# Who adds up the value rows beside the output and query projections: TensorE alone, or VectorE every second one

## The chip, the cores and the metric

The kernel runs on one core of a Trainium2 chip. The metric is the device time of one launch in microseconds (us). Of the kernel before, three runs took 4568.17 to 4576.38 us, with a median of 4569.91 us. The execution that was profiled took 4575.6 us, of which 4573.8 us lie between its first and its last instruction (its span).

## The reference, cut to what matters

The model is two layers deep and works on two groups of tokens with the same weights: 128 context tokens and 512 latent tokens, each a vector of 1024 numbers in float32. Each layer has a token mixer (one input projection, three kinds of bidirectional scans, a head-wise norm, an output projection) and then a channel mixer of experts, named PEER. It is the channel mixer, and what runs beside it, that the change touches:

```python
def _peer(u, wq, keys, pu, pv):
    ...
    q = (xt @ wq).reshape(t, PEER_HEADS, 2, PEER_DK // 2)
    s = jnp.einsum('thpk,pnk->thpn', q, keys).astype(jnp.float32)
    top_s, top_i = lax.top_k(s, PEER_TOPK)
    ...
        act = jax.nn.gelu(jnp.einsum('thkd,td->thk', jnp.take(pu, ib, axis=0), xb), approximate=False) * gb
        return jnp.einsum('thk,thkd->td', act, jnp.take(pv, ib, axis=0))
```

Every token picks 8 x 16 = 128 of 16384 experts. An expert has a row `pu` of 1024 numbers, whose product with the token gives one activation, and a row `pv` of 1024 numbers, its value row, which is added up with that activation as its weight.

## The kernel before, in words

**Tiles and slots.** The tokens are cut into tiles of 128, one token to a partition: tile 0 is the context, tiles 1 to 4 the latents, in layer 0; tiles 5 to 9 are the same in layer 1. A tile has 128 slots (one expert for each of its tokens) that are worked in 64 pairs. The rows of a slot are fetched by GpSimd with an indirect DMA into one of 8 places of a ring (`ring`, lines 388 and 2209 to 2231): `pu` and `pv` in one transfer of 128 x 8 KB in most tiles, in two transfers of 128 x 4 KB in tiles 0, 4 and 5 and in the first four pairs behind each of them (`apart`, line 173, and `halved`, line 210). GpSimd asks for slot N when slot N - 8 is done (`slot_done`, line 2198).

**What a pair costs each engine.** VectorE multiplies and adds up the 1024 products of a slot in one instruction, the dot (line 1488). ScalarE takes the gelu of the two dots (line 1752). VectorE multiplies them with the gates (`weigh`, line 1459). ScalarE then makes a diagonal 128 x 128 matrix of each weight (line 1746), and TensorE multiplies this matrix with the slot's value row and adds the result up in two banks of PSUM over the whole tile (line 2105; 128x512 twice, each in two passes, so four records a slot). For some slots VectorE adds the value row up itself, into `ACC` in SBUF: weight times row plus sum (line 1474; the first of a tile is a plain product, line 1471). At the tile's end the banks are taken out, with `ACC` added if the tile has any slot summed by VectorE (`shared`, line 250; the tail, lines 1493 to 1518, of which line 1507 runs for such tiles alone), and the tail goes on to the norm and the result.

**Which slots VectorE sums.** `summed_by_vector` (line 238) decides it by what the mixer does beside the pair, which `work_beside` (line 223) reads out of the order of work: all slots beside an input projection ("ip"), and every second slot beside a scan ("sc"), in tiles 0, 4 and 5 alone. That makes 176 of the 1280 slots: 72 in tile 0, 40 in tile 4, 64 in tile 5.

**The order of work.** Every engine walks the same written-out list, `ORDER` (line 130). It holds the mixer's steps of the groups (their ticks, line 70) and, spread between them, the pairs of experts. While the pairs of tiles 1, 2, 3, 6, 7 and 8 are worked, the mixer beside them is that of the next tile after its scans: the head norm, the output projection (`out0` to `out3`, 32 matmul records of line 2050), gating and two layer norms on VectorE (`g0` to `u2c`), the transposes of the result, the query projection (`q0` to `q7`, 128 records of line 2079) and its scores (line 2063), and then the picking of the best 16 on VectorE (`h0.0` onward, lines 1385 to 1389). Tiles 0, 4 and 5 have the next group's input projection and scans beside them, and then the same mixer work for one tile.

In pair g of such a list, VectorE does this, in order: the weigh of an earlier pair, the sums of value rows that fall to it, the two dots of pair g. In most tiles the weigh and the value sums are those of the pair just before; in tiles 0, 4 and 5 the weigh is two pairs late and the value sums are four pairs late (`VALUE_AT`, line 191). TensorE does the matmuls of a value row in the same place of the list.

Of the kernel before, what the change touches and what calls it, by code (L numbers as in the profile page):

```python
# [39 lines left out]
PAIRS = SLOTS // 2  # L40
# [17 lines left out]
MIX = ("ld", "y0", "y1", "y2", "y3", "sq", "hr", "hrr", "yn1", "yn2", "yt", "out0", "out1", "out2", "out3",  # L58
       "g0", "g1", "r1", "sta", "x1a", "x1b", "x1c", "stb", "u2a", "u2b", "u2c", "ut",
       *(f"q{h}" for h in range(8)), "sca", "scb", *(f"h{b}.{k}" for b in range(4) for k in range(5)),  # L60
       "tf", "can", *(f"p{b}.{k}" for b in range(2) for k in range(5)),
       "ba0", "oh0", "oi0", "oj0", "ba1", "oh1", "oi1", "oj1", "ix", "sma", "smd")


def halves(r, j):
# [4 lines left out]
def tick_table():  # L70

    ticks = []
    for r, (l, tiles) in enumerate(GROUPS):
        n = len(tiles)
        ticks.append((("ip", r, "go"), 0.1))
        for i in range(n):
            ticks.append((("ip", r, f"x{i}"), 6.0))
        late = []
        beside = {3: ["smt"], 4: ["gb"], 5: ["zz", "cv0"], 6: ["cv1", "cv2"], 7: ["cv3", "cv4"], 8: ["cv5"]}
        for j in range(NBLK):  # L80
            for h in halves(r, j):
                ticks.append((("ip", r, f"b{j}.{h}"), (7.0 if n > 1 else 3.5 if BLOCKS[j] not in FEAT else 1.8) if j else 3.5))
                for e in late:
                    ticks.append((("ip", r, e), 0.3))
                late = [f"e{j}.{h}"]
            for e in beside.get(j + 1, ()):
                ticks.append((("ip", r, e), 2.0))
        for e in late:
            ticks.append((("ip", r, e), 0.3))
        ticks.append((("ip", r, "met"), 0.1))  # L90
        ticks.append((("sc", r, "go"), 3.0))
        for k in range(n):
            for name in SCAN:
                ticks.append((("sc", l * TILES + tiles[k], name), 2.3))
        ticks.append((("sc", r, "met"), 0.1))
        ticks.append((("mx", r, "go"), 1.0))
        for s in tiles:
            for name in MIX:
                w = 2.5 if name in ("can", "oh0", "oh1", "oi0", "oi1", "oj0", "oj1") else 6.0 if name == "ld" else \
                    3.5 if name.startswith("out") else 1.3  # L100
                ticks.append((("mx", l * TILES + s, name), w))
        ticks.append((("mx", r, "met"), 0.1))
    return ticks


TICKS = tick_table()
# [116 lines left out]
def work_beside():  # L223


    beside, now = {}, ""
    for ev in ORDER:
        if ev[0] == "m":
            now = TICKS[ev[1]][0][0]
        elif ev[0] == "e" and ev[1] < DEPTH * TILES:  # L230
            beside[ev[1] * PAIRS + ev[2]] = now if ev[1] in (0, 4, 5) else ""
    return beside


BESIDE = work_beside()


def summed_by_vector(N):


    beside = BESIDE[N // 2]
    return beside == "ip" or (beside == "sc" and N % 2 == 1)


ON_DVE = [0]
for _n in range(DEPTH * TILES * SLOTS):
    ON_DVE.append(ON_DVE[-1] + summed_by_vector(_n))
# [99 lines left out]
def build(nc, io):  # L347
# [4 lines left out]
    with ctx:  # L352
# [657 lines left out]
        def _(ve):  # L1010
# [450 lines left out]
            def value_sums(G):  # L1461
                it = G // PAIRS
                for N in (2 * G, 2 * G + 1):
                    if summed_by_vector(N):
                        n = N % SLOTS
                        v, w = ring[:, n % RING, D:2 * D], AW[:, n % 16:n % 16 + 1]
                        ve.wait_ge(e_aw, G + 1)
                        if halved(N):
                            ve.wait_ge(e_gatv[n % RING], value_loads(N))
                        if by_vector(N) - 1 == by_vector(it * SLOTS - 1):  # L1470
                            v_.tensor_scalar(ACC, v, w, None, ALU.mult).then_inc(e_vd, 1)
                        else:
                            ve.wait_ge(e_vd, by_vector(N) - 1)
                            v_.scalar_tensor_tensor(ACC, v, w, ACC, ALU.mult, ALU.add).then_inc(e_vd, 1)  # L1474
# [66 lines left out]
        def _(ae):  # L1541
# [196 lines left out]
            def diag(G):  # L1738
                ae.wait_ge(e_aw, G + 1)
                for N in (2 * G, 2 * G + 1):  # L1740
                    if summed_by_vector(N):
                        continue
                    q = by_tensor(N) - 1
                    if q >= DIAGS:
                        ae.wait_ge(e_v, q - DIAGS + 1)
                    a_.activation(DG[:, q % DIAGS * P:(q % DIAGS + 1) * P], ident, ACT.Copy,  # L1746
                                  scale=AW[:, N % 16:N % 16 + 1]).then_inc(e_dg, 1)
# [619 lines left out]
```

## Time and profile before

| | us |
|---|---|
| median of three runs | 4569.91 |
| the profiled execution | 4575.6 |
| its span | 4573.8 |
| TensorE busy with matmuls | 3472.4 |
| VectorE busy | 3106.9 |
| GpSimd busy | 2091.7 |
| ScalarE busy | 1091.9 |

The mean granted TensorE clock is 0.889 of full speed, and the DMA queues moved 1609.52 MB, at a mean of 352 GB/s. A busy time is a sum over the span: it says which engine works most, not which one the others wait for in a given stretch. For that, the stretches are read one by one.

### The profile page before, as it was taken

Reading aid. Unit: us, or ns where it says so; the run is one execution under the profiler, and the core shown is the slowest. Engines: PE = TensorE matmul, PEld = TensorE weight load, DVE = VectorE, ACT = ScalarE, POOL = GpSimd, SP = SyncE. Lnnn points to the kernel's source line nnn. Section 1 sums busy time; section 2 is a strip of 40 time slices with the busy share of each in tenths; the row PEclk is TensorE's granted clock in tenths of the full one; section 3 lists DMA queues with packets and bytes.
Section 4 is the critical chain, followed back from the end, with each engine's and each line's share of the span. In section 5 each row is a group of like instructions: output and inputs, shape, how many; then the busy total and the mean of one; then the engine's idle time right before and its main releaser. Section 6 shows DMA issues by size and latency. Waiting matters only on the chain.

```text
span 4573.8 us, 39780 instructions
## 1 busy us (share of the span) xinstructions
PE 3472.4 (76%) x11372; PEld 1840.9 (40%) x11372; DVE 3106.9 (68%) x7047; ACT 1091.9 (24%) x2759; POOL 2091.7 (46%) x1816
## 2 busy tenths in 40 slices
PE   6647978667878878875677698857887787787776
PEld 4323766323433433434442267633343343343322
DVE  1467688676776776777667576957578578568555
ACT  1102344112122122123321133511222222222211
POOL 0015656353444343456657464634444344344443
PEclk8768978879999999997788897878899999999999
DMA  7968967889999999999899896676999999999998
GB/s 273 381 227 301 364 218 238 312 298 397 387 415 405 387 414 402 388 408 406 302 364 348 306 374 234 217 295 221 408 382 412 406 383 411 407 378 417 422 421 348
DMA packets 351100, 1609.52 MB, mean 352 GB/s; under 512 B 48624, under 2 KB 89968, under 8 KB 221856
## 3 DMA queue, kind: packets, MB, share of 16 engines
q0 software_dynamic: 241920, 1342.28, 74.6%
q1 hardware_dynamic: 108864, 264.59, 15.5%
q8 instruction: 91, 1.49, 0.1%
q14 instruction: 129, 1.06, 0.1%
q10 hardware_dynamic: 96, 0.10, 0.0%
HBM read 1569.62 MB, written 37.20 MB: 351 GB/s over the span
## 4 chain that ended last, share of the span: by engine, by line
PE 33%; DVE 27%; DMA 25%; issue 7%; POOL 3%; SPq 2%; ACT 2%; DVEq 0%; ACTq 0%; POOLq 0%
DMA big<-in_experts,big 19%; PE bank L2105 13%; DVE big L1488 9%; PE bank L1853 4%; PE bank L1848 3%; PE bank L2079 3%; PE bank L2050 3%; POOL big L2225 2%; DVE big L1474 2%; DVE big L1387 1%; DVE big L1389 1%; DVE big L1386 1%; DVE big L1388 1%; DMA big<-in_gnorm_w 1%; ACT big L1746 1%
## 5 line engine op out<-in xcount | busy, mean ns | idle before, releaser
L2105 PE MATMUL bank<-big 128*128 128x512 f32 x4416 | 2168.2, 640 | 609.2 <-ACT big L1746 570.6
L1488 DVE CUSTOM_DVE_ANT_0 big<-big 128x1024 f32<-128x1024 f32 x1280 | 1548.6, 1230 | 537.8 <-DMA big<-in_experts,big 481.5
L2225 POOL DMA_INDIRECT big<-in_experts,big x880 | 1001.4, 1138 | 1348.4 <-PE bank L2105 1226.6
L2105 PEld LDWEIGHTS bank<-big 128*128 128x128 f32 x4416 | 864.6, 204 | 1842.6 <-issue 1072.4
L2231 POOL DMA_INDIRECT big<-in_peer_v,big x400 | 495.1, 1238 | 420.2 <-PE bank L2105 203.4
L2222 POOL DMA_INDIRECT big<-in_peer_u,big x400 | 467.8, 1169 | 405.7 <-issue 277.0
L1746 ACT ACTIVATE big<-big 128x128 f32<-128x128 f32 x1104 | 389.1, 395 | 828.7 <-DVE big L1459 713.3
L1752 ACT ACTIVATE big<-big 128x2 f32<-128x2 f32 x640 | 129.9, 204 | 1409.2 <-DVE big L1488 1392.3
L1809 PE MATMUL bank<-big 128*128 128x128 f32 x240 | 46.0, 355 | 259.5 <-DVE big L1051 136.2
L1474 DVE SCALAR_TENSOR_TENSOR big<-big 128x1024 f32<-128x1024 f32 x173 | 222.2, 1284 | 9.4 <-DVE big L1459 0.3
L1853 PE MATMUL bank<-big 128*128 128x256 f32 x960 | 215.6, 385 | 12.8 <-DMA big<-in_w_in 6.6
L1848 PE MATMUL bank<-big 128*128 128x128 f32 (+1 forms) x768 | 219.3, 447 | 2.5 <-DMA big<-in_w_in 2.5
L1459 DVE TENSOR_TENSOR big<-big 128x2 f32<-128x2 f32 x640 | 104.4, 163 | 158.2 <-ACT big L1752 125.9
L1853 PEld LDWEIGHTS bank<-big 128*128 128x128 f32 x960 | 183.8, 193 | 42.6 <-DMA big<-in_w_in 9.2
L2079 PEld LDWEIGHTS bank<-big 128*128 128x128 f32 x1280 | 155.8, 198 | 22.6 <-issue 17.2
L1848 PEld LDWEIGHTS bank<-big 128*128 128x128 f32 x768 | 121.3, 200 | 97.9 <-issue 95.2
L2079 PE MATMUL bank<-big 128*128 128x128 f32 x1280 | 156.8, 281 | 3.8 <-DVE big L1401 3.8
L2050 PE MATMUL bank<-big 128*128 128x512 f32 x320 | 150.7, 619 | 3.9 <-DVE big L1348 3.9
L1809 PEld LDWEIGHTS bank<-big 128*128 128x128 f32 x240 | 38.1, 185 | 280.1 <-DVE big L1051 97.4
L1752 ACT ACT_TABLE_LOAD x109 | 139.8, 1283 | 13.0 <-SPq L414 10.4
L1488 DVE DVE_READ_ACCUMULATOR2_ANT big<- 128x1 f32 x1280 | 105.2, 82 | 0.0
L1802 PE MATMUL bank<-big 128*32 128x512 f32 x384 | 63.9, 800 | 46.8 <-DMA big<-in_w_ada 38.8
(245 smaller groups left out, 3038.6 us busy)
## 6 DMA issues: line engine op xcount, KB each, us to landing
big<-in_w_ada SPq DMA_DIRECT2D x24, 2048.0 KB, 12.9
big<-in_w_in SPq DMA_DIRECT2D x48, 1024.0 KB, 8.5
big<-modd SPq DMA_DIRECT2D x34, 512.0 KB, 21.6
big<-in_w_out SPq DMA_DIRECT2D x16, 1024.0 KB, 17.2
big<-in_peer_wq SPq DMA_DIRECT2D x16, 1024.0 KB, 26.8
big<-in_experts,big POOLq DMA_INDIRECT x880, 10.7
y_d<-big SPq DMA_DIRECT2D x20, 512.0 KB, 7.3
big<-y_d SPq DMA_DIRECT2D x20, 512.0 KB, 11.1
```

What stands on the lines that cost most here:

```text
L1474: v_.scalar_tensor_tensor(ACC, v, w, ACC, ALU.mult, ALU.add).then_inc(e_vd, 1)
L1488: v_.tensor_tensor_reduce(ring[:, j, 0:D], ring[:, j, 0:D], EU[it % 2], 1.0, 0.0, ALU.mult, ALU.add, DOT[:, n % 16:n % 16 + 1]).then_inc(e ...
L1746: a_.activation(DG[:, q % DIAGS * P:(q % DIAGS + 1) * P], ident, ACT.Copy, scale=AW[:, N % 16:N % 16 + 1]).then_inc(e_dg, 1)
L1752: a_.activation(AG[:, c], DOT[:, c], ACT.Gelu).then_inc(e_ge, 1)
L1848: i = mm(out[:, 0:n * P], w[:, k, h * P:(h + 1) * P], UT[:, k, 0:n * P], start=(k == 0), stop=(k == KC - 1))
L1853: i = mm(out[:, 256 * (q % 2):256 * (q % 2) + 256], UT[:, k, q * P:(q + 1) * P], w[:, k, :], start=(k == 0), stop=(k == KC - 1))
L2050: i = mm(ps[2 + h][:, :], YT[:, k * P:(k + 1) * P], wo[k // 2][:, k % 2, 512 * h:512 * h + 512], start=(k == 0), stop=(k == KC - 1))
L2079: i = mm(ps[2 + h // 4][:, h % 4 * P:(h % 4 + 1) * P], wq[h // 2][:, k, h % 2 * P:(h % 2 + 1) * P], U2T[:, k * P:(k + 1) * P], start=(k == ...
L2105: i = mm(ps[4 + h][:, :], DG[:, q % DIAGS * P:(q % DIAGS + 1) * P], ring[:, n % RING, D + 512 * h:D + 512 * h + 512], start=first, stop=last)
L2222: g_.indirect_dma_start(ring[:, n % RING, 0:D], None, io["peer_u"], offset(N)).then_inc(e_gat[n % RING], 16)
L2225: g_.indirect_dma_start(ring[:, n % RING, :], None, io["experts"], offset(N)).then_inc(e_gat[n % RING], 16)
L2231: g_.indirect_dma_start(ring[:, j, D:2 * D], None, io["peer_v"], offset(N)).then_inc(e_gatv[j], 16)
```

## The change

A list `PRODUCTS` names the mixer's steps from `out0` to `q7`. A pair in any tile whose nearest mixer step ahead of it in the list is one of these counts as beside "products", and every second slot of such a pair (the odd one) is summed by VectorE. The rules for input projections and scans stay as they are, for tiles 0, 4 and 5 alone.

```diff
+PRODUCTS = MIX[MIX.index("out0"):MIX.index("sca")]
+
...
-    beside, now = {}, ""
+    beside, now, heavy = {}, "", True
     for ev in ORDER:
         if ev[0] == "m":
-            now = TICKS[ev[1]][0][0]
+            (stage, _, name), _ = TICKS[ev[1]]
+            if stage == "mx":
+                now = "products" if name in PRODUCTS else ""
+            else:
+                now = stage if heavy else ""
         elif ev[0] == "e" and ev[1] < DEPTH * TILES:
-            beside[ev[1] * PAIRS + ev[2]] = now if ev[1] in (0, 4, 5) else ""
+            heavy = ev[1] in (0, 4, 5)
+            beside[ev[1] * PAIRS + ev[2]] = now
...
-    return beside == "ip" or (beside == "sc" and N % 2 == 1)
+    return beside == "ip" or (beside in ("sc", "products") and N % 2 == 1)
```

Followed through the list, the rule takes in pairs 15 to 30 of each of tiles 1, 2, 3, 6, 7 and 8 (16 slots a tile), pairs 47 to 51 of tile 0 (5 slots), pairs 36 to 43 of tile 4 (8 slots) and pairs 49 to 52 of tile 5 (4 slots): 113 slots. No slot goes the other way. VectorE then sums 289 slots and TensorE 991. Tiles 1, 2, 3, 6, 7 and 8 become `shared`, so their tails add `ACC` to the banks and have the one further instruction of line 1507.

## Rows read from the trace of the kernel before

**Rows 1.** The page: busy shares, the chain's shares by engine, two groups of instructions.
```profile
PE 3472.4 (76%) x11372; PEld 1840.9 (40%) x11372; DVE 3106.9 (68%) x7047; ACT 1091.9 (24%) x2759; POOL 2091.7 (46%) x1816
...
PE 33%; DVE 27%; DMA 25%; issue 7%; POOL 3%; SPq 2%; ACT 2%; DVEq 0%; ACTq 0%; POOLq 0%
...
L2105 PE MATMUL bank<-big 128*128 128x512 f32 x4416 | 2168.2, 640 | 609.2 <-ACT big L1746 570.6
L1488 DVE CUSTOM_DVE_ANT_0 big<-big 128x1024 f32<-128x1024 f32 x1280 | 1548.6, 1230 | 537.8 <-DMA big<-in_experts,big 481.5
```
**Rows 2.** Busy times by stretch: tile 2 in five parts, then tile 9.
```profile
core 0: us, PE busy (x) PEld busy (x) DVE busy (x) ACT busy (x) POOL busy (x), PEclk, DMA share, GB/s
1339.80:1425.90 86.10, 62.99 (x125) 25.45 (x124) 54.88 (x97) 19.01 (x50) 33.06 (x29) 0.88 1.01 420
1425.90:1459.90 34.00, 34.00 (x80) 14.95 (x79) 17.10 (x33) 5.51 (x18) 12.67 (x12) 1.00 0.98 380
1459.90:1486.10 26.20, 21.02 (x53) 8.76 (x51) 24.01 (x42) 10.44 (x22) 13.82 (x12) 1.00 1.00 409
1486.10:1537.20 51.10, 48.55 (x215) 30.76 (x216) 29.93 (x91) 10.54 (x33) 16.83 (x17) 1.00 0.93 351
1537.20:1684.40 147.20, 111.34 (x236) 44.17 (x235) 120.00 (x312) 29.69 (x92) 70.67 (x60) 0.97 1.01 414
4260.00:4540.00 280.00, 211.12 (x449) 82.39 (x448) 151.43 (x284) 53.24 (x171) 115.91 (x112) 0.98 1.01 422
```
**Rows 3.** The same view: pairs 15 to 34 of tile 1 and of tile 8.
```profile
1080.80:1192.60 111.80, 103.72 (x347) 54.56 (x346) 70.95 (x164) 26.62 (x72) 44.20 (x41) 1.00 0.95 364
...
3979.60:4090.70 111.10, 103.59 (x347) 54.50 (x346) 70.71 (x164) 26.62 (x72) 44.72 (x41) 1.00 0.94 365
```
**Rows 4.** VectorE in order of time, tile 2: start, length, instruction, [idle before it <-releaser].
```profile
1458.39 1.42 DVE L1355 TENSOR_TENSOR big<-bank,big 128x512 f32<-128x512 f32 x2 [2.99 <-PE bank L2050]
...
1504.46 0.69 DVE L1404 COPY big<-bank 128x512 f32<-128x512 f32 x1 [6.91 <-PE bank L2079]
...
1514.50 0.16 DVE L1459 TENSOR_TENSOR big<-big 128x2 f32<-128x2 f32 x1 [4.14 <-ACT big L1752]
...
1527.99 0.16 DVE L1459 TENSOR_TENSOR big<-big 128x2 f32<-128x2 f32 x1 [1.61 <-ACT big L1752]
```
**Rows 5.** TensorE in order of time, tile 2.
```profile
1427.27 3.60 PE L2050 MATMUL bank<-big 128*128 128x512 f32 x8
1430.70 7.04 PE L2105 MATMUL bank<-big 128*128 128x512 f32 x16
...
1490.24 3.73 PE L2079 MATMUL bank<-big 128*128 128x128 f32 x32
```
**Rows 6.** VectorE in order of time, tile 0: a value row summed by VectorE.
```profile
831.23 0.17 DVE L1459 TENSOR_TENSOR big<-big 128x2 f32<-128x2 f32 x1
831.34 1.29 DVE L1474 SCALAR_TENSOR_TENSOR big<-big 128x1024 f32<-128x1024 f32 x1
832.54 1.22 DVE L1488 CUSTOM_DVE_ANT_0 big<-big 128x1024 f32<-128x1024 f32 x1
```
**Rows 7.** Busy times by stretch: around the query projection of tile 1, beside tile 0.
```profile
856.00:866.00 10.00, 3.67 (x8) 1.44 (x8) 9.00 (x17) 5.30 (x10) 5.86 (x5) 0.93 1.03 409
866.00:875.00 9.00, 5.56 (x25) 5.16 (x26) 5.29 (x8) 1.98 (x6) 2.08 (x2) 0.51 0.56 199
```
**Rows 8.** The same view: picking the best, in tiles 0, 4 and 5.
```profile
890.00:968.00 78.00, 47.14 (x106) 21.35 (x105) 73.13 (x246) 11.15 (x32) 39.56 (x34) 0.80 0.67 227
...
2385.00:2462.00 77.00, 59.85 (x119) 24.84 (x117) 73.62 (x236) 12.03 (x39) 55.88 (x47) 0.87 0.89 324
3098.00:3176.00 78.00, 45.47 (x101) 20.67 (x100) 73.20 (x245) 12.11 (x32) 32.50 (x30) 0.76 0.63 215
```
**Rows 9.** VectorE in order of time, tile 4.
```profile
2371.36 0.69 DVE L1404 COPY big<-bank 128x512 f32<-128x512 f32 x1 [10.77 <-PE bank L2079]
...
2385.05 0.16 DVE L1459 TENSOR_TENSOR big<-big 128x2 f32<-128x2 f32 x1 [3.76 <-ACT big L1752]
```
**Rows 10.** All instructions of line 1507: duration in ns (least, median, most), first and last start.
```profile
L1507 DVE TENSOR_TENSOR big<-big x3: 1216/1220/1221, 1001.4 to 3206.7; 128x1024 f32<-128x1024 f32 x3
```

## The prediction, made before the changed kernel was run

> **What bounds the kernel now.** I read the page first. TensorE is busy 76% and VectorE 68%, and the chain that ended last is split between TensorE, VectorE and the DMAs, 33, 27 and 25% [rows 1]: no engine bounds the whole, so the stretches decide. The windows view gives them. In tile 9, with no mixer beside it, the DMA engines are full at 422 GB/s [rows 2]. A pair moves 2 x 128 x 8 KB = 2.097 MB, so 4.97 us a pair is the floor. In tile 2 the first part (pairs 0 to 14) runs at 420 GB/s and the last (35 to 63) at 414: DMA-bound, and nothing done there by TensorE or VectorE can show. Between them lie pairs 15 to 34, and there the transfers slow down [rows 2]: "out" (pairs 15 to 20) takes 34.0 us at 380 GB/s with TensorE busy 34.0 of 34.0; "norm" (21 to 25) takes 26.2 us at 409 with VectorE busy 24.0; "query" (26 to 34) takes 51.1 us at 351 with TensorE busy 48.6. The stretch is alike in all six such tiles: 111.8 us in the first, 111.1 in the last [rows 3]. What it moves (111.3 us at a mean of 374 GB/s) would take 98.6 us at 422, so 12.7 us a tile is the most that can be had, 76 us in six tiles.
>
> VectorE in order of time shows how TensorE holds the rest up: VectorE waits 2.99 us for the output projection (line 1355), 6.91 us for the fourth query block (line 1404), and 4.14 us and later 1.61 us for a gelu, which stands behind ScalarE's copies of the scores that TensorE has not made yet [rows 4].
>
> **The change part by part.** *Taken from TensorE.* Two slots, 16 records, take 7.04 us with the tail of the last, and 8 records of that shape start 3.43 us before the next block [rows 5]: 1.72 us for a slot at full clock. 113 slots are 194 us of its 2168 us in this line [rows 1], and 452 of the 4416 records. ScalarE makes 113 diagonals fewer; it is idle beside them.
>
> *Added to VectorE.* A sum starts 1.20 us before the dot behind it (831.34 to 832.54) [rows 6]: 1.20 us a slot, 136 us in all. The sum waits for the weigh just before it and for the last sum, both VectorE's own; in tiles 0, 4 and 5 also for the landing of its value row, which was asked for three pairs earlier. Behind it stand the pair's dots, and behind those ScalarE's gelu and GpSimd's gather. On the other side an odd slot is now free 1.3 us after its weigh, not after both matmuls, so GpSimd asks sooner.
>
> *Tiles 1, 2, 3, 6, 7, 8, worked out for tile 2.* "Out": 5 slots off TensorE are 8.6 us; it no longer holds VectorE, the 2.99 us go, and VectorE's added 5 or 6 sums (7.2 us) fit beside 17.1 of 34.0 us busy. What is late next is the landing of the rows. VectorE is 3.0 us early. "Norm": VectorE had no room (24.0 of 26.2). Five sums stand before the end of the second norm: 5 x 1.20 = 6.0 us, less 3.0: the transposes start 3.0 us late, and the dots behind them, with a sixth sum, 4.2 us. "Query": TensorE does three value rows fewer up to the fourth block (5.2 us), so line 1404 comes 5.2 - 3.0 = 2.2 us early, VectorE having used up most of its 6.91 us of waiting. Then one row fewer before the first scores (3.9 early), one before the last query block (5.6), one before the last scores (7.3). VectorE's sums fit into its waits for gelus, 4.14 and 1.61 us among them. The weigh at 1527.99 comes some 7.0 us early if the clock stays.
>
> It may not. In "norm" TensorE now has 6 x 1.72 = 10.3 us of work in some 32 us, about a third; before it had 21.0 of 26.2 at a granted clock of 1.00 [rows 2]. The nearest rows are beside tile 0: busy 3.67 of 10 us, then a granted clock of 0.51 for 9 us when the query projection begins [rows 7]. The 5.56 us busy there would be about 2.8 us at full clock, so 2.8 us are lost, straight on the path to line 1404, and the 7.0 become 4.2 us. I take 4.2, as the row that is like it says: 6 x 4.2 = 25 us gained. Ends: 76 us (above), and a loss of 6 x 4.2 = 25 us, if the lateness of "norm" stays and "query" gives nothing back.
>
> The Trainium skill ("TensorE: Matmul & The Clock Gate", § HAM oscillation) has gaps between matmuls send TensorE back to half its clock, which speaks against taking matmuls away. The rows just named show it (0.93, then 0.51); by the rule each tile loses the 2.8 us, without it the six tiles would give 42 us.
>
> *Tiles 0, 4 and 5: 17 slots.* Their sums come four pairs late, so most fall not beside the products but into the picking of the best, where VectorE is busy 73.1 of 78, 73.6 of 77 and 73.2 of 78 us, with DMAs at 227, 324 and 215 GB/s [rows 8]: VectorE is the bound. Tile 0: four of five sums there, 4.8 us, less one row of TensorE's before the first scores, 1.7: 3.1 us. Tile 5: four sums, 4.8 us. Tile 4: two before the transposes (2.4), three in the picking (3.6), three hidden in waits of 10.77 and 3.76 us [rows 9], less two rows of TensorE's (3.4): 2.6 us. Together 10.5 us lost. Ends: a gain of 5 us, if only TensorE's three rows count, and a loss of 17 x 1.20 = 20 us.
>
> *Tails.* Six instructions of line 1507 more, 1.22 us each [rows 10], at the head of the next tile, where VectorE has 54.9 of 86.1 us and the DMAs bind [rows 2]: nothing; without that cover 7.3 us.
>
> *Sum.* -25 + 10.5 = -14 us on the profiled 4575.6 us (span 4573.8), so 4561.6. That execution was 5.7 us above the median of the runs; a median of 4555 us is what I expect. The ends add up to -81 and +52 us: 4489 to 4622.
>
> **The rivals.** *Full clock* (0.16). If the half value rows, at 1.72 us in each 6 us, keep TensorE's clock up, 42 - 11 = 31 us: 4539. For it: the clock was 1.00 through the whole of "norm" and "query" before. Against: rows 7.
>
> *The DMAs bind anyway* (0.17). The pairs ahead and behind run at 420 and 414 GB/s; if the ring's eight places already carry the transfers over most of the slow part, the six tiles give only what tiles 0, 4 and 5 lose, some 11 us: 4570. For it: "norm" runs at 409. Against: 351 GB/s in "query". The Trainium skill ("Perfetto Trace Analysis", § Roofline) says that a single core is bounded by its 16 DMA engines, at about 435 GB/s. The 422 of tile 9 agrees; the 351 does not reach it, and where it does the change is worth nothing.
>
> *VectorE becomes the bound* (0.15). Place: from the output projection's end to line 1404. Price: 4.2 us a tile as above, if TensorE, at half clock through the whole query projection, saves nothing: 25 + 11 = 36 us, 4606. It decides from the point where the saved 5.2 us before line 1404 are used up by the clock: two stretches like rows 7 do that. For it: VectorE at 92% in "norm". Against: 11 us of VectorE's waits on TensorE behind it.
>
> That the change does not do what it says can't be for the six tiles; for tiles 0, 4 and 5 it is so, and is in the sum.
>
> **How the numbers follow.** The forecast has 0.52. What can be told from no change is 0.2%, 9 us. Faster by more: four fifths of the forecast's 0.52 (its -14 us are 5 us beyond the bound) and the full clock, 0.58. Within: an eighth of the forecast's (0.06) and nearly all of the DMA case, 0.22. Slower: the VectorE case and what is left of those two, 0.20. The range goes from 4522 (the full clock, with 17 us more of the 76 recovered) to 4588 (half of the VectorE case); the forecast's own is 4540 to 4568.
>
> **What would show it.** Right: line 1474 at 280 instructions with line 1471 at 9, line 2105 at 3964 records; in pairs 15 to 34 of the six tiles about 107 us in place of 111.3; no wait left at line 1355; at line 1404 a wait of 1 to 4 us; the granted clock below 1.00 around the transposes; the picking in tiles 0, 4 and 5 3 to 5 us longer. Wrong: line 1404 waiting 6 us or more (TensorE not relieved), "query" still at 51 us, "norm" longer by more than 8 us, or rows landing late in "out" with the DMAs below 400 GB/s.

## The result, and the profile after

The changed kernel took 4550.81 us (median of six runs, 4541.99 to 4556.74) beside 4569.81 us for the kernel before on the same chip (six runs): a ratio of 0.9953, with a 95% interval of 0.994 to 0.9967, so 19 us less. The execution that was profiled took 4549.83 us, of which its span is 4548.0; before, the span was 4573.8. What follows compares these two traces, and all lines of the new kernel stand 7 higher (1355 is now 1362, and so on).

The page first, to be read against [rows 1]: engine totals, the chain's shares, and the groups of the value row on TensorE (line 2112), the dot (1495) and the value row on VectorE (1481).

```profile
PE 3311.0 (73%) x10920; PEld 1750.1 (38%) x10920; DVE 3255.1 (72%) x7166; ACT 1057.8 (23%) x2646; POOL 2145.6 (47%) x1816
...
DVE 31%; PE 28%; DMA 27%; issue 8%; POOL 3%; ACT 2%; SPq 2%; DVEq 0%; ACTq 0%; POOLq 0%
...
L2112 PE MATMUL bank<-big 128*128 128x512 f32 x3964 | 2019.0, 656 | 726.1 <-ACT big L1753 681.4
L1495 DVE CUSTOM_DVE_ANT_0 big<-big 128x1024 f32<-128x1024 f32 x1280 | 1548.0, 1229 | 475.3 <-DMA big<-in_experts,big 421.7
...
L1481 DVE SCALAR_TENSOR_TENSOR big<-big 128x1024 f32<-128x1024 f32 x280 | 360.7, 1288 | 12.5 <-DVE big L1466 0.3
```

452 records have left TensorE's line, and VectorE has become the largest share of the chain, 31% in place of 27%, with TensorE at 28 in place of 33. VectorE is busy 148 us more, TensorE 161 us less, and the whole is 26 us shorter. So nearly all of what was taken from one engine was paid by another, and the stretches must show where the difference came out.

Tile 2, cut at the same pairs as in [rows 2]: pairs 0 to 14, "out" (15 to 20), "norm" (21 to 25), "query" (26 to 34), and the rest.

```profile
1336.70:1423.40 86.70, 61.74 (x125) 24.69 (x124) 56.21 (x97) 19.01 (x50) 31.07 (x29) 0.90 1.01 420
1423.40:1454.40 31.00, 28.09 (x66) 12.05 (x65) 23.84 (x40) 4.35 (x14) 17.81 (x14) 0.99 1.00 405
1454.40:1486.80 32.40, 18.70 (x30) 6.54 (x29) 30.21 (x48) 9.06 (x17) 12.15 (x10) 0.64 0.98 391
1486.80:1529.70 42.90, 39.00 (x191) 25.68 (x190) 36.57 (x97) 8.59 (x25) 20.70 (x17) 1.00 1.00 396
1529.70:1676.70 147.00, 115.30 (x233) 45.83 (x234) 119.93 (x312) 29.68 (x92) 73.40 (x59) 0.93 1.01 410
```

"Out" fell from 34.0 to 31.0 us, "norm" rose from 26.2 to 32.4 with VectorE busy 30.2 of it, and "query" fell from 51.1 to 42.9. The first and the last part, which the DMAs bind, moved by less than 1 us. The granted clock in "norm" is 0.64, where it was 1.00.

VectorE in order of time, tile 2, the places of [rows 4] (start, length, instruction, [idle before it <-releaser]).

```profile
1451.54 1.41 DVE L1362 TENSOR_TENSOR big<-bank,big 128x512 f32<-128x512 f32 x2
...
1484.67 0.69 DVE L1408 COPY big<-bank 128x512 f32<-128x512 f32 x1 [1.28 <-PE bank L1816]
...
1498.70 0.69 DVE L1411 COPY big<-bank 128x512 f32<-128x512 f32 x1 [1.45 <-PE bank L2086]
...
1507.90 0.16 DVE L1466 TENSOR_TENSOR big<-big 128x2 f32<-128x2 f32 x1 [0.27 <-ACT big L1759]
...
1511.36 1.23 DVE L1495 CUSTOM_DVE_ANT_0 big<-big 128x1024 f32<-128x1024 f32 x1 [0.84 <-DMA big<-in_experts,big]
...
1516.32 1.23 DVE L1495 CUSTOM_DVE_ANT_0 big<-big 128x1024 f32<-128x1024 f32 x1 [1.24 <-DMA big<-in_experts,big]
...
1519.93 0.16 DVE L1466 TENSOR_TENSOR big<-big 128x2 f32<-128x2 f32 x1
```

The 2.99 us at the output projection are gone, the 6.91 us at the fourth query block (now line 1411) are 1.45, and no weigh between pairs 26 and 34 waits more than 0.3 us for a gelu. In tile 2 VectorE's waits for gelus in "query" fell from 10.4 to 1.1 us in all. Its waits for the landing of rows are about as long as before (3.0 us, two of them above, where they were 3.3), and they are now the largest that are left there.

To follow the prediction's steps, the starts of six instructions on VectorE were read in each of the six tiles and counted from the first dot of pair 15. Means, in us:

| | before | after | foreseen | measured |
|---|---|---|---|---|
| gating behind the output projection (line 1355) | 32.5 | 28.6 | 3.0 early | 3.9 early |
| copy of the transposes (before: line 1401) | 59.7 | 61.6 | 3.0 late | 1.9 late |
| first dot of pair 26 | 60.5 | 63.7 | 4.2 late | 3.2 late |
| copy of the fourth query block (line 1404) | 78.8 | 76.6 | 2.2 early at full clock, 0.6 late with its price | 2.2 early |
| weigh of pair 32 | 102.3 | 96.8 | 7.0 early, 4.2 with the clock's price | 5.5 early |
| first dot of pair 35 | 111.6 | 106.6 | | 5.0 early |

Six tiles at 5.0 us are 30 us. Two further profiles of kernels with the same code in these six tiles, shown below, have 4.5 and 4.2 us in place of 5.0, so 25 to 30 us is what the profiles support. The three agree within 0.4 us up to the weigh of pair 32 and differ most behind it. In tiles 0, 4 and 5 the cost shows where it was foreseen. Pairs 52 to 55 of tile 0 and of tile 5, before and then after:

```profile
891.40:931.30 39.90, 27.16 (x69) 12.59 (x67) 36.87 (x163) 6.17 (x18) 19.59 (x18) 0.89 0.73 254
3089.30:3131.80 42.50, 33.47 (x120) 19.00 (x119) 34.30 (x156) 6.36 (x17) 18.01 (x18) 0.91 0.64 220
```

```profile
891.70:935.40 43.70, 21.92 (x42) 9.26 (x40) 40.67 (x167) 4.97 (x15) 20.79 (x18) 0.76 0.67 223
3078.10:3125.70 47.60, 28.91 (x105) 16.64 (x105) 39.36 (x160) 5.96 (x16) 16.31 (x17) 0.79 0.56 188
```

Three whole sums on VectorE fall into this part of tile 0 and four into that of tile 5: 3.8 and 5.1 us more of its work, and 3.8 and 5.1 us more in the length, so each sum is paid in full. The pair just ahead of it in tile 0, pair 51, became shorter, 8.3 us in place of 10.0; that is the row that TensorE no longer does there. In tile 4 pairs 40 to 47 went from 58.1 to 60.5 us. The three together are 11 us. All twelve profiles of this study say the same over wider parts: the six kernels with these sums are longer than the six without them by 3.4 us in tile 0 (pairs 46 to 62), 3.2 in tile 4 (36 to 54) and 4.5 in tile 5 (48 to 62), in the mean. So 25 to 30 less 11 are 14 to 19 us, beside the 19 us of the medians. (The span is 25.8 us shorter; whole tiles of single profiles differ by more than the change makes, as the last section shows.)

### The profile page after: what moved, and what is told of

Same layout as the page of the kernel before. It is cut to its first block, busy times and chain, and to the rows that moved or that the text cites. A ratio compares the mean times of both kernels' runs of the same rounds, so it can differ in the third digit from the quotient of the medians.

```text
span 4548.0 us, 38972 instructions
## 1 busy us (share of the span) xinstructions
PE 3311.0 (73%) x10920; PEld 1750.1 (38%) x10920; DVE 3255.1 (72%) x7166; ACT 1057.8 (23%) x2646; POOL 2145.6 (47%) x1816
## 4 chain that ended last, share of the span: by engine, by line
DVE 31%; PE 28%; DMA 27%; issue 8%; POOL 3%; ACT 2%; SPq 2%; DVEq 0%; ACTq 0%; POOLq 0%
DMA big<-in_experts,big 20%; PE bank L2112 10%; DVE big L1495 10%; PE bank L1860 4%; PE bank L2086 3%; PE bank L1855 3%; DVE big L1481 3%; PE bank L2057 2%; POOL big L2232 2%; DVE big L1394 1%; DVE big L1393 1%; DMA big<-modd 1%; DVE big L1396 1%; DMA big<-in_gnorm_w 1%; DVE big L1395 1%
## 5 line engine op out<-in xcount | busy, mean ns | idle before, releaser
L2112 PE MATMUL bank<-big 128*128 128x512 f32 x3964 | 2019.0, 656 | 726.1 <-ACT big L1753 681.4
L2232 POOL DMA_INDIRECT big<-in_experts,big x880 | 1049.7, 1193 | 1258.5 <-PE bank L2112 1112.7
L2112 PEld LDWEIGHTS bank<-big 128*128 128x128 f32 x3964 | 783.6, 207 | 1886.3 <-issue 1011.6
L1753 ACT ACTIVATE big<-big 128x128 f32<-128x128 f32 x991 | 353.9, 396 | 785.9 <-DVE big L1466 705.3
L1481 DVE SCALAR_TENSOR_TENSOR big<-big 128x1024 f32<-128x1024 f32 x280 | 360.7, 1288 | 12.5 <-DVE big L1466 0.3
L1860 PEld LDWEIGHTS bank<-big 128*128 128x128 f32 x960 | 183.3, 192 | 44.5 <-DMA big<-in_w_in 10.6
L2086 PEld LDWEIGHTS bank<-big 128*128 128x128 f32 x1280 | 158.8, 201 | 25.6 <-issue 19.7
L1855 PEld LDWEIGHTS bank<-big 128*128 128x128 f32 x768 | 118.1, 195 | 96.5 <-issue 94.5
L1816 PEld LDWEIGHTS bank<-big 128*128 128x128 f32 x240 | 40.5, 196 | 297.4 <-DVE big L1058 98.4
L2057 PE MATMUL bank<-big 128*128 128x512 f32 x320 | 149.3, 614 | 3.9 <-DVE big L1355 3.9
```

Source lines behind the costliest of these rows:

```text
L1855: i = mm(out[:, 0:n * P], w[:, k, h * P:(h + 1) * P], UT[:, k, 0:n * P], start=(k == 0), stop=(k == KC - 1))
L1860: i = mm(out[:, 256 * (q % 2):256 * (q % 2) + 256], UT[:, k, q * P:(q + 1) * P], w[:, k, :], start=(k == 0), stop=(k == KC - 1))
L2057: i = mm(ps[2 + h][:, :], YT[:, k * P:(k + 1) * P], wo[k // 2][:, k % 2, 512 * h:512 * h + 512], start=(k == 0), stop=(k == KC - 1))
L2086: i = mm(ps[2 + h // 4][:, h % 4 * P:(h % 4 + 1) * P], wq[h // 2][:, k, h % 2 * P:(h % 2 + 1) * P], U2T[:, k * P:(k + 1) * P], start=(k == ...
L2112: i = mm(ps[4 + h][:, :], DG[:, q % DIAGS * P:(q % DIAGS + 1) * P], ring[:, n % RING, D + 512 * h:D + 512 * h + 512], start=first, stop=last)
L2232: g_.indirect_dma_start(ring[:, n % RING, :], None, io["experts"], offset(N)).then_inc(e_gat[n % RING], 16)
```

## The experiments

Each kernel was run beside the kernel before on one chip, so each has a ratio of its own. The diffs are against the changed kernel. The table gathers what was read: the ratio with its 95% interval, and the means over tiles 1, 2, 3, 6, 7 and 8 of the three parts and of the stretch of pairs 15 to 34, from one profile each. The first row stands for the kernel before, and runs that share a letter shared a chip.

| | ratio | out | norm | query | stretch |
|---|---|---|---|---|---|
| before | 1 | 34.0 | 26.4 | 51.1 | 111.6 |
| the change | 0.9953 (0.994 to 0.9967) | 31.4 | 32.3 | 42.9 | 106.6 |
| six tiles only (a) | 0.9909 (0.9885 to 0.9933) | 31.3 | 32.3 | 43.8 | 107.4 |
| tiles 0, 4, 5 only (a) | 1.003 (1.0018 to 1.0042) | 34.0 | 26.3 | 51.3 | 111.7 |
| six, without the norm (a) | 0.9871 (0.9849 to 0.9893) | 31.6 | 26.0 | 45.2 | 102.7 |
| the change, TensorE kept busy (a) | 0.9923 (0.9903 to 0.9943) | 31.2 | 32.0 | 42.4 | 105.6 |
| the change again (b) | 0.9961 (0.9947 to 0.9975) | 31.5 | 32.4 | 43.3 | 107.1 |
| six, output part only (b) | 0.9968 (0.9954 to 0.9982) | 31.5 | 26.0 | 51.2 | 108.7 |
| six, query part only (b) | 0.9914 (0.9894 to 0.9934) | 34.0 | 26.5 | 44.9 | 105.4 |
| six, both, one pair earlier (b) | 0.986 (0.9838 to 0.9881) | 30.2 | 28.6 | 42.8 | 101.5 |
| the change, TensorE idle in the norm (c) | 0.9962 (0.9943 to 0.9981) | 31.0 | 32.6 | 44.1 | 107.7 |
| the change, TensorE light in the query (c) | 0.9912 (0.9884 to 0.9939) | 31.3 | 32.4 | 42.1 | 105.8 |

### Six tiles only, and tiles 0, 4 and 5 only

```diff
-                now = "products" if name in PRODUCTS else ""
+                now = "products" if name in PRODUCTS and not heavy else ""
```

> The rule for products holds in tiles 1, 2, 3, 6, 7 and 8 alone (96 slots); tiles 0, 4 and 5 keep the sums of the kernel before. My theory, that the two sets of tiles pull against each other: about 29 us below the kernel before, 4540 us, since pairs 15 to 34 of the six tiles still take about 106 us where they took 111.3, and the some 10 us lost in tiles 0, 4 and 5 come back. Rival, that all of the gain is in the six tiles and the sums in tiles 0, 4 and 5 are hidden: no faster than the changed kernel, 4551 us.

The other half has `and heavy` in that place.

> The rule for products holds in tiles 0, 4 and 5 alone (17 slots). My theory: some 10 us slower than the kernel before, 4580 us, with the picking of the best longer by 1.2 us for each sum that falls there, in tiles 0 and 5 above all. Rival, hidden: 4570 us, within 3 us of the kernel before.

Measured: 0.9909 for the six (a gain of 31 to 53 us) and 1.003 for the three (a loss of 8 to 19 us). The signs are as the prediction's sum has them. The loss holds its 10.5 us; the gain is larger than its 25. The stretches of the six give 6 x 4.2 = 25 us, and the whole six tiles 29 us, in the profile of this run. Another 14.5 us of its span are in tile 5, whose code is that of before: 10 of them at a single pair, of which more below. So the times bear out both signs and the size of the loss, and the stretches the size of the gain that was foreseen.

### Without the norm

Only pairs 15 to 20 and 26 to 30 of the six tiles have a sum on VectorE: 11 slots a tile in place of 16.

```diff
-PRODUCTS = MIX[MIX.index("out0"):MIX.index("sca")]
+PRODUCTS = ("out0", "out1", "out2", "out3", "ut", *(f"q{h}" for h in range(8)))
...
+                now = "products" if name in PRODUCTS and not heavy else ""
```

> As six_only, but without the pairs beside gating and the two layer norms (21 to 25): 11 slots a tile, beside the output and query projections alone. My theory, that VectorE is the bound in that part and each sum there is lost: that part goes back from 32 us to about 27 us, and the stretch of pairs 15 to 34 from 106 to some 101 us, so 25 to 30 us less than six_only, about 4512 us. Rival, that the landing of the rows is the bound already in the changed kernel: the stretch stays above 104 us and the time is within 10 us of six_only, 4530 to 4540 us.

Tile 2, "out", "norm" and "query":

```profile
1427.40:1458.70 31.30, 28.08 (x65) 12.25 (x64) 23.87 (x40) 4.35 (x14) 15.88 (x14) 0.97 0.94 371
1458.70:1484.50 25.80, 21.29 (x44) 8.53 (x42) 23.75 (x42) 9.76 (x20) 11.69 (x10) 0.77 1.01 422
1484.50:1529.50 45.00, 41.16 (x196) 27.02 (x196) 36.62 (x96) 9.20 (x28) 20.47 (x18) 1.00 1.00 405
```

"Norm" is back at 25.8 us, with the DMAs full at 422 GB/s. The stretch falls to 102.7 us, 4.7 below the six tiles alone on the same chip. Five sums in the norm are 6 us of VectorE, and the norm itself is 6.3 us shorter without them (32.3 to 26.0 in the mean): VectorE binds there, as the prediction said. The 4.7 us at the end of the stretch are not VectorE's alone. Without these sums TensorE has one row more to do ahead of the query projection ("query" is 1.4 us longer in the mean), and it begins that projection at full clock in all six tiles, which the changed kernel does in three (below). By the times the step is 0.4% (0.9871 beside 0.9909, 17 us; the intervals just touch), by the stretches 28 us.

### The output part alone, the query part alone

Both leave tiles 0, 4 and 5 as they were before.

```diff
-PRODUCTS = MIX[MIX.index("out0"):MIX.index("sca")]
+PRODUCTS = ("out0", "out1", "out2", "out3")
```

> The sum moves to VectorE in pairs 15 to 20 alone (beside the output projection), in tiles 1, 2, 3, 6, 7 and 8; tiles 0, 4 and 5 as in the kernel before. My theory, that each part of the stretch is bounded by one engine and that what is won at line 1355 is handed on: out 34 to about 31 us, norm about 26, query still about 50 since TensorE has the same rows to do there; pairs 15 to 34 at about 109 us in place of 111.3, so 6 x 2.5 = 15 us less than before, a ratio near 0.997. Rival (the output part only shifts a wait): the 3 us come back as a longer wait at line 1404, the stretch stays at 111 us and the time within 5 us of before.

```diff
-PRODUCTS = MIX[MIX.index("out0"):MIX.index("sca")]
+PRODUCTS = ("ut", *(f"q{h}" for h in range(8)))
```

> The sum moves in pairs 26 to 30 alone (beside the query projection), in the same six tiles; the rest as before. My theory: out 34 and norm 26 us as before, query 51 to about 45 us, since three value rows fewer stand ahead of the fourth query block (3 x 1.72 us) and two more behind; the stretch at about 104.5 us, 6 x 6.8 = 40 us less than before, a ratio near 0.991; out_only and query_only then add up to no_norm's gain (about 52 us). Rival (the query part is bounded by the landing of the rows, and what counts is the start handed on from the output projection): the query part gives 3 us or less a tile, under 20 us in all.

"Out", "norm" and "query" of tile 2, first of the output part alone, then of the query part alone:

```profile
1426.50:1457.40 30.90, 28.07 (x66) 12.21 (x65) 23.82 (x40) 4.35 (x14) 17.56 (x14) 1.00 1.00 407
1457.40:1483.30 25.90, 19.76 (x43) 7.89 (x41) 23.85 (x43) 9.78 (x20) 12.04 (x10) 0.80 1.01 421
1483.30:1534.40 51.10, 48.58 (x215) 30.78 (x216) 30.08 (x91) 10.52 (x33) 15.91 (x18) 1.00 0.92 351
```

```profile
1417.20:1451.30 34.10, 34.10 (x81) 14.98 (x80) 17.13 (x34) 5.51 (x18) 15.22 (x12) 1.00 0.97 372
1451.30:1478.70 27.40, 22.39 (x53) 9.37 (x51) 23.93 (x42) 10.47 (x22) 12.72 (x12) 0.94 1.00 409
1478.70:1524.70 46.00, 41.16 (x196) 26.99 (x196) 35.98 (x96) 9.18 (x28) 21.25 (x19) 1.00 0.99 397
```

Each part is relieved alone and leaves the others as they were: out 34.0 to 30.9 with query still 51.1, and query to 46.0 with out still 34.1. The stretches fall by 2.9 and 6.2 us, together 9.1, and without the norm the two together gave 8.9: they add up. The times say the same: 0.32% and 0.86%, 15 and 39 us, where 15 and 40 were expected. Both rivals fall: the gain of the output part does not come back as a wait at the fourth query block, and the query part is not held by the landing of the rows.

### One pair earlier

```diff
-            beside[ev[1] * PAIRS + ev[2]] = now
+            if heavy:
+                beside[ev[1] * PAIRS + ev[2]] = now
+            else:
+                beside[ev[1] * PAIRS + ev[2]] = "products" if ev[1] < 9 and (15 <= ev[2] < 20 or 25 <= ev[2] < 31) else ""
```

(Tiles 0, 4 and 5 have no sums beside the products in it.)

> As no_norm (11 slots a tile in the six tiles, none in the norm's window but its edge), moved one pair: pairs 15 to 19 and 25 to 30 in place of 15 to 20 and 26 to 30. The row of pair 25 stands on TensorE directly ahead of the query projection, that of pair 20 behind the output projection. If TensorE still sets line 1404 in no_norm, one row fewer ahead of it (1.72 us) makes the stretch 101 us in place of 102.7, and the time 10 us less than no_norm's. If the landing of the rows sets it (the floor is 98.6 us), the time is within 5 us of no_norm's.

"Norm" and "query" of tile 2:

```profile
1452.40:1480.80 28.40, 21.80 (x50) 9.15 (x51) 25.25 (x43) 10.99 (x23) 12.51 (x11) 0.94 1.01 422
1480.80:1524.20 43.40, 38.99 (x191) 25.68 (x190) 36.74 (x96) 8.59 (x25) 21.88 (x17) 1.00 1.01 419
```

The stretch is 101.5 us, and the copy of the fourth query block starts 1.9 us earlier than without the norm (70.6 us behind the first dot of pair 15 in place of 72.5), of which 1.2 are left at its end. The DMAs now run at 422 and 419 GB/s through both parts, so what bounds is the landing of the rows, and there is little more to be had: the floor is 98.6 us. The stretch is near the 101 us of the theory that TensorE still set line 1404 without the norm. At 4506.57 us (median of six runs, 4499.33 to 4522.09) this kernel has the lowest time of the study, 1.2 to 1.6% below the kernel before, and 50 us below the changed kernel on the same chip. Against the version without the norm, which ran on another chip, 0.986 and 0.9871 can't be told apart, so the times do not decide between the two theories.

### The changed kernel again

> The changed kernel once more, beside the three runs below on one chip, so that they can be set against it as well as against the kernel before. Every theory: a ratio of about 0.995 to the kernel before (19 to 26 us less), and pairs 15 to 34 of the six tiles at about 106.7 us again, with the granted clock at 0.6 to 0.75 in pairs 21 to 25 and at 0.96 or more in the query projection.

0.9961, with a stretch of 107.1 us: as the first time, within the intervals. Its granted clock has the same shape, 0.64 in "norm" and 0.98 in "query" (means of the six tiles).

### TensorE kept busy, TensorE idle: the price of the clock

The first adds 16 small matmuls, or 8, behind the value rows of pairs 20 to 24, whose results nobody reads:

```diff
+                it, g = divmod(G, PAIRS)
+                if not apart(it) and BESIDE[G] == "products" and 20 <= g <= 24:
+                    for _ in range(16 if g < 24 else 8):
+                        mm(ps[6][:, 0:P], ident, ones, start=True, stop=True)
```

> The changed kernel with 8 or 16 small matmuls of constants into an idle bank behind the value row of each of pairs 20 to 24 of the six tiles, which keep TensorE at work beside the norms; they feed nothing. The prediction's term, that the fall of the granted clock costs 2.8 us a tile: 17 us less than the changed kernel, about 4534 us. What its trace suggests instead, that the clock is back before the query projection begins: the granted clock of that part goes from 0.64 to over 0.9 and the time stays within 5 us of the changed kernel, 4551 us.

The second cuts TensorE's own rows there from 512 to 16 columns, and so leaves most of their sum out:

```diff
+                    wide = 16 if not apart(it) and it < 9 and 20 <= n // 2 <= 24 else 512
                     for h in (0, 1):
-                        i = mm(ps[4 + h][:, :], DG[:, q % DIAGS * P:(q % DIAGS + 1) * P],
-                               ring[:, n % RING, D + 512 * h:D + 512 * h + 512], start=first, stop=last)
+                        i = mm(ps[4 + h][:, 0:wide], DG[:, q % DIAGS * P:(q % DIAGS + 1) * P],
+                               ring[:, n % RING, D + 512 * h:D + 512 * h + wide], start=first, stop=last)
```

> The changed kernel, with TensorE's even value rows of pairs 20 to 24 of the six tiles cut from 512 to 16 columns (most of the row's sum is left out); VectorE's sums stay. TensorE then has almost nothing to do for some 25 us before the transposes. In the changed kernel the granted clock was 0.50 to 0.73 there and 1.00 from the query projection on, and sixteen or eight small matmuls more in each of these pairs gained 1.1 us a tile, not the 2.8 of the prediction. Theory A (the price is paid only where the clock is still low when the query projection begins, and the half-rate value rows just ahead of it bring it up): without them the query projection begins at half clock, its first blocks take twice as long, the wait at the fourth query block's copy grows from 1.5 to 4 us or more, the query part goes from 42.9 to 45 us or more, the stretch to 108 or more. Theory B (the transposes and the row of pair 25 are enough, or the landing of the rows hides it): query stays at 43 us and the stretch at 106 to 107 us, the norm at 32.

"Norm" and "query" of tile 2, first with TensorE kept busy, then with TensorE idle:

```profile
1464.50:1496.50 32.00, 28.33 (x174) 21.64 (x173) 30.26 (x48) 9.13 (x17) 12.03 (x10) 0.97 1.00 410
1496.50:1538.70 42.20, 38.67 (x191) 25.75 (x189) 36.46 (x97) 8.36 (x25) 20.67 (x17) 1.00 0.98 386
```

```profile
1463.00:1495.40 32.40, 6.54 (x25) 5.71 (x26) 30.21 (x48) 9.05 (x17) 13.19 (x10) 0.52 1.01 420
1495.40:1539.10 43.70, 40.73 (x192) 26.45 (x191) 36.22 (x96) 8.37 (x25) 18.95 (x17) 0.96 0.90 360
```

The three kernels have the same VectorE work, and their clocks in "norm" are 0.97, 0.64 and 0.52. The copy of the fourth query block starts 75.0, 76.6 and 77.8 us behind the first dot of pair 15 (means of the six tiles), and the stretch is 105.6, 106.6 and 107.7 us. So a TensorE that comes out of an empty "norm" is 2.8 us late at that copy, just what the prediction charged. The changed kernel, whose even rows still run in "norm", is late by about 1.5 of these, and by 1.1 at the end of the stretch. (The two further profiles of the same code, in the changed kernel again and in six tiles only, make that 1.9 and 1.7 at the copy and 1.6 and 1.8 at the end.) At the end of the stretch the kernel with TensorE idle, at 107.7 us, can't be told from these, at 106.6 to 107.4. Neither theory of the last expectation came out clean: its query part grew to 44.1 us, between the 43 of one and the 45 of the other.

The times leave the size open. Keeping TensorE busy gave 0.9923, and the changed kernel 0.9953 and 0.9961 in runs of its own: 14 to 17 us, where the prediction's 2.8 us a tile would be 17, but the intervals touch or nearly touch. On the chip of 0.9923 itself, six tiles only and the loss of tiles 0, 4 and 5 add up to 4547 us, 4 above the 4543.31 of this kernel.

Why it pays less can be read in TensorE's order of time at the end of "norm": of tile 2 of the changed kernel, of tile 2 with TensorE idle (where line 2113 is 2112), and of tile 7 of the changed kernel.

```profile
1479.13 3.78 PE L2112 MATMUL bank<-big 128*128 128x512 f32 x4 [2.21 <-ACT big L1753]
1483.45 1.67 PE L1816 MATMUL bank<-big 128*128 128x128 f32 x8 [0.53 <-DVE big L1387]
1486.10 1.99 PE L2112 MATMUL bank<-big 128*128 128x512 f32 x4 [0.98 <-ACT big L1753]
1487.92 3.73 PE L2086 MATMUL bank<-big 128*128 128x128 f32 x32
```

```profile
1492.03 1.97 PE L1816 MATMUL bank<-big 128*128 128x128 f32 x8 [3.28 <-DVE big L1387]
1494.97 3.70 PE L2113 MATMUL bank<-big 128*128 128x512 f32 x4 [0.98 <-ACT big L1753]
1498.51 3.73 PE L2086 MATMUL bank<-big 128*128 128x128 f32 x32
```

```profile
3682.06 3.78 PE L2112 MATMUL bank<-big 128*128 128x512 f32 x4 [0.98 <-ACT big L1753]
3685.63 4.05 PE L2086 MATMUL bank<-big 128*128 128x128 f32 x32
```

In tile 2 of the changed kernel the value row of pair 24 takes 3.78 us, twice the 1.88 that such a row takes in the query projection: it runs at 1.2 GHz. The row behind the transposes takes 1.99 us, so the clock is back at 2.4 GHz before the query projection begins. With TensorE idle ahead of them, that row still takes 3.70 us, and only the query block after it has its 3.73 us as in [rows 5].

That is not so in every tile. In tile 7 of the changed kernel the row behind the transposes takes 3.78 us as well. In the three profiles with this code it takes 3.5 to 3.8 us in 10 of the 18 tiles and 1.99 in the other 8. From the first dot of pair 26 to the copy of the fourth query block it is 11.9 us with TensorE kept busy, 12.0 in the mean of the 8 tiles, 13.8 in the mean of the 10, and 14.2 with TensorE idle, where all six tiles have the slow row. So the price is not smaller everywhere: 8 tiles pay next to nothing of it, and 10 pay 2.0 us. That the half-rate rows ahead of the transposes bring the clock back where it comes back is likely, as none of the six tiles without them has it, but why it comes back in some tiles and not in others stays open.

### TensorE light in the query

The same cut to 16 columns, at the value rows of pairs 26 to 34.

> The changed kernel, with TensorE's value rows of pairs 26 to 34 of the six tiles (14 slots) cut from 512 to 16 columns (most of their sum is left out): 14 x 1.7 = 24 us of TensorE's work less beside the query projection. VectorE's work, the transfers and all orders stay. If TensorE still bounds the query part of the changed kernel (busy 39.0 of 42.9 us), it falls to 38 us or below and the stretch to 102 or below, 28 us less in all than the changed kernel. If the landing of the rows and VectorE (busy 36.6) bound it by now, it stays at 41 to 43 us and the stretch at 105 to 107.

"Query" of tile 2:

```profile
1487.90:1528.60 40.70, 26.82 (x191) 24.49 (x189) 36.34 (x96) 8.37 (x25) 22.74 (x18) 0.85 1.01 411
```

TensorE is busy 26.8 of 40.7 us in place of 39.0 of 42.9, the mean wait at the fourth query block falls from 2.4 to 0.4 us, and yet the query part shortens only from 42.9 to 42.1 us in the mean (43.3 in the second profile of the changed kernel) and the stretch by 0.8 (1.3). TensorE no longer bounds that part in the changed kernel: the landing of the rows and VectorE (36.3 of 40.7 us) do. By the times this kernel is 0.9912, lower than the changed kernel by more than the 5 to 8 us that the stretches give; its intervals are the widest of all, from four runs.

## Why the prediction came out, step by step

**The bound.** Right. Pairs 15 to 34 were held by TensorE in "out" and "query" and by VectorE in "norm". The parts taken singly show it: the first two are each relieved alone and add up, and the third is 6.3 us longer when VectorE is given five sums more there.

**The six tiles, up to the query projection.** Right in kind, one term undersized. The working took VectorE's wait at line 1355 (2.99 us [rows 4]) as all that "out" can give; in all six tiles VectorE reaches that line with no wait, 3.9 us early in the mean; before, it also waited for rows at the dots of these pairs, 12.5 us in all in tile 2, of which 5.5 are left, and that TensorE gave the places of such rows back late was not counted. (That the late places caused these waits is argued, not shown.) From there the sums count as foreseen: five of 1.20 us make 2.1 us late at the transposes (measured 1.9) and a sixth 3.3 us at the dots of pair 26 (3.2). So the lateness of 3.0 and 4.2 us was overstated by 1 us, by this first term. That VectorE had no room in "norm" holds: it is idle for 2.2 us there in tile 2 before and after (24.0 of 26.2, 30.2 of 32.4).

**The clock: the term that was mis-sized.** The fall came as foreseen, in the same place: 0.64 in "norm". Its price was put at 2.8 us a tile on the path to line 1404. By the stretches it was 1.5 to 1.9 there and 1.1 to 1.8 at the end; the times do not tell this from 2.8. The 2.8 us were worked out from [rows 7], where the clock was 0.51 when the query projection began. With TensorE idle in the norm the low clock reaches the row just ahead of the projection in all six tiles, in the changed kernel in three; in the other three the clock was back at 1.00 before that row. At a full clock (TensorE kept busy) the weigh of pair 32 came 7.1 us early, for the 7.0 of the working. Luck is in that match: VectorE was 1.5 us less late at the pair-26 dots than the working has it, which would have made it 8.5, and that weigh waited for TensorE's scores no longer. The Trainium skill ("TensorE: Matmul & The Clock Gate", § HAM oscillation) has idle gaps send the clock to half and advises to keep TensorE warm: the trace agrees with the fall, and here keeping it warm is worth 1.1 to 1.8 us a tile by the stretches.

**The query: the landing of the rows.** This was not in the forecast's sum, and stood only as a rival (*the DMAs bind anyway*). That rival was wrong for the whole, as 51.1 fell to 42.9 us, but it takes the last of the gain: of 5.5 us at the weigh of pair 32 (7.1 with TensorE kept busy) 5.0 (6.1) are left at pair 35, and a lighter TensorE brings only 0.8 more. In the two other profiles with this code 4.5 and 4.2 us are left of 5.7. So 4.2 to 5.0 us a tile beside the forecast's 4.2: 1 us less lateness and a smaller price of the clock on one side, the landing on the other. That the total came so near is luck in part, as terms that were off the one way and the other nearly cancel.

**Tiles 0, 4 and 5.** Right. 3.8, 2.4 and 5.1 us in the picking, or 3.4, 3.2 and 4.5 over the wider parts of twelve profiles: 11 in all, beside the 3.1, 2.6 and 4.8, or 10.5, foreseen. Alone they cost 0.3% (8 to 19 us). Where VectorE was the bound, a sum there costs its 1.2 us.

**The tails.** Right: line 1507 (now 1514) has nine instructions of 1.22 us, six of them new, and the part of tile 2 in which one falls lasts 86.7 us in place of 86.1.

**The sum.** 25 to 30 gained and 11 lost for 25 and 10.5 foreseen. 4550.81 us lies 4 below the 4555 forecast, and well inside the forecast's own range. Two of the three rivals fall by the runs: VectorE did not become the bound of the whole stretch (line 1404 is reached early, not late), and the DMAs did not hide the gain. The full clock did not come by itself, but with TensorE kept busy the stretch fell by 6.1 us, toward its 7. Of the signs of being wrong that the prediction named, one came near: in tile 3 "out" ran at 393 GB/s, below its 400, with VectorE waiting 6.0 us there for rows; in the other five tiles it was 401 to 412.

**What the change left.** Five of the sixteen sums of a tile stand in "norm", where VectorE is the bound, and 17 stand in tiles 0, 4 and 5, where they come out in the picking. Leaving both out gives 0.986 to 0.987 in place of 0.995. The change was drawn around the stretch of the mixer's products; the gain was only in the two parts of it in which TensorE was the bound.

## What to carry to other kernels

Shares over the whole span (TensorE 76%, VectorE 68%) say nothing of which way work should be moved; busy time over elapsed time, part by part (34.0 of 34.0, 21.0 of 26.2, 48.6 of 51.1 us), says it for each part, and an edit drawn by a name in the code should be cut at those parts. A value row that left TensorE won where TensorE was full and cost its 1.2 us where VectorE was full; where the transfers and VectorE were, an emptier TensorE brought 0.8 us. When a granted clock falls in the trace, look at what runs when the next long work begins, and in more than one tile: here the price was due there, in about half of the tiles, and not in the stretch where the number is low.

## What the runs showed of the hardware

**The clock.** In tile 2 of the changed kernel the first part of "norm" has a granted clock of 0.67, the end 0.56, and the next 16 us, in which the query projection begins, 1.00; the transfers go from 423 to 333 GB/s in those last 11 us:

```profile
1454.40:1475.00 20.60, 10.62 (x14) 3.12 (x13) 19.89 (x31) 7.35 (x12) 7.54 (x6) 0.67 1.02 423
1475.00:1486.00 11.00, 7.38 (x15) 2.95 (x13) 9.51 (x17) 1.66 (x5) 4.62 (x4) 0.56 0.91 333
1486.00:1502.00 16.00, 15.90 (x96) 12.07 (x97) 13.87 (x23) 1.86 (x7) 7.68 (x6) 1.00 0.98 356
```

So a clock that the windows show low for 30 us need not reach the work behind it, though in 10 of 18 tiles it did, and the fall costs little where VectorE binds anyway: in tile 2 the even rows of "norm" fitted into their 6 us at 2.6 to 3.8 us each.

**An issue that takes 5 or 9 us.** In tile 5, whose code up to there is the same in all kernels, pair 34 took 12.9 to 13.1 us in four of the twelve profiles and 21.4 to 22.9 in eight, the kernel before among them. SyncE's queue first differs at the issue of the loads of line 848 (855 after), which takes some 3.8 us longer; how the rest of the 9 to 10 us comes about behind it was not followed. Three of these, before, after, and six tiles only:

```profile
2831.94 8.74 SPq L848 DMA_DIRECT2D big<-ctok_d  x2
```

```profile
2819.40 8.71 SPq L855 DMA_DIRECT2D big<-ctok_d  x2
```

```profile
2818.44 4.94 SPq L855 DMA_DIRECT2D big<-ctok_d  x2
```

What makes the issue long is not settled. All six kernels with sums beside the products of tiles 0, 4 and 5 have the long one, and two of the other six (counting the kernel before); the added sums of tile 5 lie behind that pair, so they can't be its direct cause, and twelve single profiles are too few to exclude chance. It is a reason to compare stretches rather than spans between single profiles: at a span, this one place is worth half of what the change gave.
